# 72 constant matmuls in TensorE's wait ahead of the delta rule's inversion levels

## The edit

TensorE gets 72 more matmuls between the last `prepare` and `levels(0)`. They multiply two constants (a bf16 identity and a bf16 mask, 128 x 512 of result), all into one PSUM bank, and nothing reads the results. They start once VectorE has read from that bank the last pass's key products of the first head. `levels(0)` follows on TensorE.

```diff
     AT_ONCE = 9
+    IDLE_PRODUCTS = 72
     SHARE = -(-(STEPS - AT_ONCE) // EARLY)
...
             for n in range(PASSES):
                 prepare(n)
+            pe.wait_ge(s_lt, upto(LAST, 0))
+            for _ in range(IDLE_PRODUCTS):
+                nc.tensor.matmul(ps(LAST)[0][:, :], k.ident_b[:, :], flat(not_up_b[:, :, :]), start=True, stop=True)
             levels(0)
             for t in range(EARLY):
                 state(t)
```

## The computation

```python
def chunk_gated_delta_rule(q, k, v, g, beta):
    ...
    L = jnp.where(strict, jnp.einsum('bhnid,bhnjd->bhnij', k_beta, k) * decay, 0.0)
    t_inv = lax.linalg.triangular_solve(eye + L, jnp.broadcast_to(eye, L.shape),
                                        left_side=True, lower=True, unit_diagonal=True)
    u = jnp.einsum('bhnij,bhnje->bhnie', t_inv, v_beta)
    w = jnp.einsum('bhnij,bhnjd->bhnid', t_inv, k_beta * jnp.exp(g)[..., None])
    ...
    def step(S, inp):
        v_new = u_c - jnp.einsum('bhcd,bhde->bhce', w_c, S)
        o_c = (jnp.einsum('bhcd,bhde->bhce', qd_c, S)
               + jnp.einsum('bhij,bhje->bhie', a_c, v_new))
        S = S * jnp.exp(gl_c)[..., None, None] + jnp.einsum('bhcd,bhce->bhde', kd_c, v_new)
        return S, o_c
```

## The kernel as it stood

| | before |
|---|---|
| time, median of 3 runs | 898.65 us (896.8 to 900.25) |
| profiled execution's own time | 899.48 us |
| its span, slowest core (core 3) | 897.8 us |
| spans of the eight cores | 889.1 to 897.8 us |
| TensorE (PE) busy | 786.6 us, 88% |
| VectorE (DVE) busy | 517.7 us, 58% |
| ScalarE (ACT) busy | 354.1 us, 39% |
| GpSimd (POOL) busy | 163.0 us, 18% |
| mean granted TensorE clock, core 3 | 0.933 |

### Profiler output for the unedited kernel

The page is one execution under the profiler, slowest core; times in us unless marked ns, Lnnn a source line. Parts: engine busy times, 40 slices in busy tenths (PEclk is TensorE's granted clock), DMA queues, the critical chain, the costliest instruction groups (busy, mean ns, idle before and its releaser), DMA issues. The chain is left out here.

```text
span 897.8 us, 14215 instructions; the slowest of 8 cores (889.1 to 897.8 us)
## 1 busy us (share of the span) xinstructions
PE 786.6 (88%) x5546; PEld 697.4 (78%) x5546; DVE 517.7 (58%) x1067; ACT 354.1 (39%) x773; POOL 163.0 (18%) x163
## 2 busy tenths in 40 slices
PE   2899999999869999999999988929779868986597
PEld 1799998888748887888888888829779736766596
DVE  2554543433425777655454553896954659996681
ACT  3655541311323434333333334623233457663440
POOL 1000002632200111110000007400000115434320
PEclk9999999999979999999999999955967979999699
DMA  5643424332261344445355249101116959530341
GB/s 139 217 128 111 113 38 130 94 86 78 82 154 26 81 112 118 107 122 147 86 144 146 78 130 245 37 2 49 48 49 131 231 114 275 114 101 7 116 165 48
DMA packets 132707, 98.64 MB, mean 110 GB/s; under 512 B 14240, under 2 KB 120736, under 8 KB 132512
## 3 DMA queue, kind: packets, MB, share of 16 engines
q1 hardware_dynamic: 132640, 97.74, 41.1%
HBM read 70.98 MB, written 26.74 MB: 109 GB/s over the span
## 5 line engine op out<-in xcount | busy, mean ns | idle before, releaser
L58 PE MATMUL ap_ps<-ap_w_hi,h_hi 128*128 128x260 f32 (+1 forms) x400 | 133.9, 335 | 5.8 <-DVE ap_w_lo L416 4.3
L60 PE MATMUL ap_ps<-ap_w_hi,h_lo 128*128 128x260 f32 (+1 forms) x400 | 131.0, 328 | 0.0
L59 PE MATMUL ap_ps<-ap_w_lo,h_hi 128*128 128x260 f32 (+1 forms) x400 | 130.5, 326 | 0.0
L752 DVE SCALAR_TENSOR_TENSOR cp_acc<-cp_ps,taps,cp_acc 128x512 f32<-128x512 f32 (+2 forms) x96 | 72.0, 750 | 72.1 <-ACT cp_acc L688 69.9
L58 PE MATMUL cp_ps<-h_hi,cp_kv_hi 128*128 128x512 f32 x256 | 102.1, 399 | 5.3 <-DVE cp_kv_lo L741 5.3
L59 PE MATMUL cp_ps<-h_lo,cp_kv_hi 128*128 128x512 f32 x256 | 100.9, 394 | 0.0
L60 PE MATMUL cp_ps<-h_hi,cp_kv_lo 128*128 128x512 f32 x256 | 100.9, 394 | 0.0
L58 PEld LDWEIGHTS ap_ps<-ap_w_hi,h_hi 128*128 128x128 f32 x400 | 76.9, 192 | 12.7 <-DVE ap_w_lo L416 5.0
L60 PEld LDWEIGHTS ap_ps<-ap_w_hi,h_lo 128*128 128x128 f32 x400 | 76.8, 192 | 6.4
L59 PEld LDWEIGHTS ap_ps<-ap_w_lo,h_hi 128*128 128x128 f32 x400 | 76.9, 192 | 5.9
L58 PE MATMUL cp_ps_own<-h_hi,cp_own_hi 128*128 128x256 f32 (+1 forms) x224 | 65.5, 292 | 3.4 <-DVE cp_own_lo L741 3.4
(11 more groups left out here) (263 smaller groups left out, 1791.4 us busy)
## 6 DMA issues: line engine op xcount, KB each, us to landing
w_stage<-in_w_in SPq DMA_DIRECT2D x48, 512.0 KB, 5.6
ap_x_ring<-in_x SPq DMA_DIRECT2D x16, 512.0 KB, 5.1
k_s<-ap_x_ring SPq DMA_DIRECT2D x32, 256.0 KB, 2.8
a_s<-cp_out_t SPq DMA_DIRECT2D x32, 256.0 KB, 3.6
early_keys<-k_s SPq DMA_DIRECT2D x12, 512.0 KB, 20.2
v_s<-ap_v_out SPq DMA_DIRECT2D x16, 256.0 KB, 2.8
dl_K<-a_s SPq DMA_DIRECT2D x16, 256.0 KB, 5.9
dl_V<-a_s SPq DMA_DIRECT2D x16, 256.0 KB, 4.6
```

The source lines that it names most:

```text
L58: nc.tensor.matmul(out, w_hi, x_hi, start=first, stop=False)
L59: nc.tensor.matmul(out, w_hi, x_lo, start=False, stop=False)
L60: return nc.tensor.matmul(out, w_lo, x_hi, start=False, stop=last)
L752: nc.vector.scalar_tensor_tensor(part, bank(turn, back, start), taps[:, tap_tile(turn), TAPS - 1 - back:TAPS - back], part, ALU.mult, ALU. ...
```

## Expected

The prediction took the stage's path to go through TensorE once VectorE delivers the first transposed inverse. Levels 7.7 us later, less 2.5 us back, made it about 5 us slower: 903.5 us, range 897 to 907.

## On the chip

New time over old: 1.0043, so close to no change.

The kernel became slower by 0.43%: 902.58 us median with the change against 898.64 us before it, a ratio of 1.0043 with a 95% interval of 1.0029 to 1.0057. That is some 3.9 us.

What follows compares the result with a forecast made beforehand.

Steps and rivals of the forecast that it cites:

- the class to which it gave 0.37: Whole kernel: the time with the change stays within 0.5% of the time before, chance 0.37.
- overshoot: TensorE ahead of the inversion levels: the 72 products end near 606.6, so the levels start 7.7 us later than 598.92.
- The strongest rival, that the levels hold full clock: Inversion levels: no idle gap ahead, the 14 us halve, state starts fast; some 12 us back against 7.7; faster had 0.13.
- they stay at half clock: First group's 64-wide level on TensorE: its 14 us stay at half clock, so nothing is won back there.
- what comes back: First group's 32-wide level: starting at full clock halves TensorE's 6.5 us, but not ScalarE's copies; an estimated 2.5 us back.
- nothing behind the levels absorbs it: After the inversion levels: no later stage takes up any of the net delay of about 5 us.

## Looking back

### Why the prediction came out right, and which term was off

The forecast was 903.5 us with a range of 897 to 907, about 5 us slower, and 902.58 us was measured, a ratio of 1.0043 (1.0029 to 1.0057). It had given the larger chance, 0.50, to a slowdown of more than 0.5%; 0.43% fell in the class to which it gave 0.37.

**Main cause: overshoot, right in mechanism and size.** The forecast let the 72 products start about 8.4 us before VectorE's transpose, run 4.7 us at half clock, end 18.1 us after their start and hold the inversion levels up by 7.7 us. On the slowest core they started 8.3 us before it, ran 5.6 us at clock 0.50 and 12.8 us at 1.00, and TensorE went from the last one into the levels without a gap; over the eight cores the levels started 7.5 us later (9.6 us after the transpose began, against 2.1). That this is the cause is shown by starting the same 72 products some 7 us earlier, into another bank, so that they ended ahead of the levels: 0.995 of the time before (0.9916 to 0.9983), 0.93%, or 8.4 us, below the change. Half as many products at the place of the change took 0.9923 (0.9886 to 0.996).

**The strongest rival, that the levels hold full clock: refuted by the trace.** It would have brought 894.5 us. The clock stood at 1.00 when the levels began, fell 4.3 us into them, and then the 64-wide products kept TensorE busy for all of 13.4 us at 0.50, as they had before the change. The forecast that they stay at half clock was right.

**The term that was mis-sized: what comes back.** The forecast had 2.5 us, all of it from the full clock in the first group's 32-wide level, and then "nothing behind the levels absorbs it". Measured were 1.4 us there (8.0 us to 6.6 us) and another 1.45 us in the second group's levels (24.4 us to 22.95 us), where the clock had not been aimed at. So it is in part luck that the sum came close: what the forecast's own mechanism gave back was little more than half of its 2.5 us, and a gain that it did not know of made up for the rest. The second part is no effect of the clock. Where its 32-wide products follow each other quickly, TensorE stalls at fixed places of its stream of instructions that lie 128 products (256 instructions with their weight loads) apart, until the next block of instructions is there: in the profiles of all kernels of this document each of the 111 stalls ends 1.26 to 1.57 us after the last packet on the queue that carries instructions. 72 more products move those places, and the second group is left with one stall, of 0.6 us (median of the cores), in place of two, of 1.0 and 1.2 us. With 36 products of only 8 columns, which take 1 us and leave the clock at 0.50, the second group's levels fell to 22.4 us and the kernel took 0.997 of the time before (0.995 to 0.9989). With 128 products, which move the stream by one whole distance, the stalls returned to their old places (the first of the second group's on five of the eight cores), the second group's levels took 24.05 us and the kernel 1.000 (0.9984 to 1.0017), although the clock was at 1.00 when the first group's levels began.

**What the clock itself is worth is little.** With 36 products added either way, in TensorE's wait and without overshoot, the first group's 32-wide level took 7.3 us where the clock had stayed at 0.50 (products of 8 columns) and 6.7 us where it had been raised (512 columns). Part of what the clock gives goes into the stall: behind the same 247th product it lasted 0.24 us in the first case and 1.1 us in the second, medians of the cores. Where two stalls follow each other, 3.45 to 4.0 us pass from the end of the one to the end of the next (before, and with 128 products), and TensorE works only 2.5 us of them, at clock 0.50: where it already idles at the lower clock, a higher one has little to give. Over the whole kernel no gain of the clock shows either. By the median of the eight cores in place of the slowest, 72 early products, 36 of 512 columns and 36 of 8 columns all stand at 0.995 to 0.996 of the time before, with the clock raised ahead of the levels in two of them and not in the third.

**Not settled.** The two gains account for about 2.9 of the roughly 3.6 us between the 7.5 us of delay and the 3.9 us measured. From the first to the last score product of the attention the cores took 82.05 us before, 80.9 us with the change and 80.85 to 81.1 us in the three other runs that shifted the stream, but 82.5 us with 128 products. No idle time of the kind above shows there; what differs is the granted clock: before, core 0 took 80.6 us at a mean clock of 0.975 and core 6 83.9 us at 0.928, and the mean stood under 0.96 on four of the eight cores before, on five with 128 products, and on four of the 32 in the other four profiles. Why it did is open, and as there is one profile of each kernel it may be chance. Open is also what sets the 1.26 to 1.57 us between a packet's end and the next product.

### What to carry to other kernels

Filler work on an in-order engine has to end before the wait that it fills ends: take its length at the clock it really starts with, and from the place where it really starts (72 products fitted when they started some 7 us earlier; behind the late semaphore 36 did). Adding instructions also moves every later one in the engine's stream: before crediting a small gain to the clock, look for idle rows without a releaser that sit at the same instruction on all cores, compare them with the packets of the instruction queue, and test with as many instructions that do almost nothing. A clock raised ahead of a stage is worth only as much of that stage as it survives, here 4.3 us on the slowest core.

### What was not expected of the hardware

- TensorE idles 0.2 to 1.9 us without a releaser at fixed instructions, 128 products apart, in stretches of 32-wide products, and each time goes on 1.26 to 1.57 us after the end of a 16,384-byte packet on the instruction queue; in this kernel that is 3.15 us in all (median of the cores), nowhere but in the two 32-wide levels, and 36 narrow products that take 1 us cut it to 0.75 us.
- 36 products of 128 x 8 went through in 1.0 us (587.0 to 587.9 from first to last start), at granted clock 0.50 before and after them.
- The 64-wide float32 products left the clock at 0.50 through 13.4 us of uninterrupted work, while the bf16 products of 512 columns had it at 1.00 after 5.6 us.
